# A two-block transformer step: the first mixer's opening units multiply the raw, gain-weighted tokens, and the loads and turns at the start are put in another order

### What is the reference?

```python
def rmsnorm(x, g):
    xf = x.astype(jnp.float32)
    y = xf * lax.rsqrt(jnp.mean(xf * xf, axis=-1, keepdims=True) + EPS)
    return (y * g.astype(jnp.float32)).astype(x.dtype)
...
def even_mixer(xn, w_in, conv_a, pool_w, pool_scale, w_out):
    z = xn @ w_in
    h, gb, gc, u = jnp.split(z, [A_WIDTH, 2 * A_WIDTH, 3 * A_WIDTH], axis=-1)
    y = jnp.concatenate([short_conv_mixer(h, gb, gc, conv_a),
                         pool_mixer(u, pool_w, pool_scale)], axis=-1)
    return y @ w_out
...
    h = x
    for layer in range(DEPTH):
        i = layer // 2
        if layer % 2 == 0:
            h = h + even_mixer(rmsnorm(h, ev_norm_mix[i]), ev_w_in[i], ev_conv_a[i],
                               ev_pool_w[i], ev_pool_scale[i], ev_w_out[i])
...
        h = h + cross_attn(rmsnorm(h, xa_norm[layer]), mem, xa_norm_mem[layer],
                           xa_wq[layer], xa_wkv[layer], xa_wo[layer])
```

### What was edited?

`norm_ev` becomes a `raw_norm`: VectorE multiplies each pair of turned feature chunks by the gain of the norm right behind the copy to `h`, into `memT` as a scratch; units 0 and 1 of the projection multiply these, and their banks are scaled by the inverse root before ScalarE copies them out. The means of squares are taken between the halves of unit 0; the root is spread behind it. The gain of this norm is loaded and turned by itself first. Both halves of x are issued by SyncE, then the first weight block as two loads of 256 columns, one for each unit, each with a semaphore of its own, and the other small rows behind them. TensorE runs ten products of zeros ahead of the first turns and ten behind the turns of x. The small rows are turned between the halves of unit 1, the memory behind unit 1. `m_tok` and `counts` lie elsewhere. The memory's means of squares and root come two units later.

```diff
@@ -297,9 +297,9 @@
         CPAD = C_CONV // 2
         cpad = z.rearrange("p a t -> p (a t)")[:, 0:KD * (T + 2 * CPAD)].rearrange("p (k t) -> p k t", k=KD)
         x_tok = z.rearrange("p a t -> p (a t)")[:, 0:TC * D].rearrange("p (c d) -> p c d", c=TC)
-        m_tok = z.rearrange("p a t -> p (a t)")[:, TC * D:2 * TC * D].rearrange("p (c d) -> p c d", c=TC)
+        m_tok = kT.rearrange("p a t -> p (a t)").rearrange("p (c d) -> p c d", c=TC)
         rows = att[:, 0:ROW_TILES * P].rearrange("p (n d) -> p n d", n=ROW_TILES)
-        counts = kT[:, 0:4, :]
+        counts = vtok.rearrange("p c d -> p (c d)")[:, 4 * P:4 * P + 4 * T].rearrange("p (g t) -> p g t", g=4)
         pool_w = vtok.rearrange("p c d -> p (c d)")[:, 0:4 * P].rearrange("p (g d) -> p g d", g=4)
         memn = sq
         conv_out = att[:, 1032:1032 + 4 * T].rearrange("p (k t) -> p k t", k=4)
@@ -674,10 +674,10 @@
             sum_of(st)
             return st
 
-        def raw_norm(h_at, raw):
+        def raw_norm(h_at, raw, bank=None):
 
             even = count(evened, 2)
-            st = norm(h_at, freed=(evened, even + 2))
+            st = norm(h_at, freed=(evened, even + 2), bank=bank)
             st.even, st.raw, st.raws, st.begun = even, raw, count(raw_ready, 4), None
             return st
 
@@ -816,10 +816,12 @@
         ROUND_BANKS, RESULT_BANKS = ((0, 1, 2), (3, 6, 7)), (4, 5)
 
 
-        turn_fills = [fill_turn((h_ready, count(h_ready, 1) + 1)) for _ in range(4)]
-        norm_ev = norm(4)
-        col_fills = [fill_turn((cols_ready, i + 1)) for i in range(2)]
-        turn_fills += [fill_turn((h_ready, count(h_ready, 1) + 1)) for _ in range(4)]
+        turn_fills = [fill(bank, (h_ready, count(h_ready, 1) + 1)) for bank in (4, 6, 2, 3)]
+        mix_col_fill = fill(1, (cols_ready, 1))
+        norm_ev = raw_norm(4, memT, 5)
+        col_fills = [fill(bank, (cols_ready, i + 2)) for i, bank in enumerate((6, 4))]
+        turn_fills += [fill(bank, (h_ready, count(h_ready, 1) + 1)) for bank in (6, 4, 6, 4)]
+        turn_at[0] = 3
         EV_BLOCKS = (3, 0, 2, 1)
         ev_in = linear(A["ev_w_in"][0], 0, 4 * A_W, proj_ready, starts=[A_W * i for i in EV_BLOCKS])
         norm_mem = norm(8, False, freed=(mem_scaled, 4), bank=5)
@@ -1343,6 +1345,7 @@
             for i, name in enumerate(("pos_k", "pos_v")):
                 r0 = ROW_AT[name] % P
                 SMALL.append((rows[r0:r0 + CMP_L, ROW_AT[name] // P, half], A["od_cmp_pos_2"][0, i]))
+        MIX_ROW = SMALL.pop(0)
         N_ROWS = len(SMALL)
         EARLY = [(counts, counts_dram), (pool_w, A["ev_pool_w"][0].rearrange("g c d -> c g d"))]
         LATE = [(b2v[:], b2[1:2, :]),
@@ -1357,6 +1360,8 @@
                       (router2[:, l, :, EG:], A["moe_we_2"][l].rearrange("(k p) n -> p k n", p=P))]
         N_EARLY, N_LATE, ROWS_BY_SP = len(EARLY), len(LATE), N_ROWS // 2
         rows_landed = sem("rows_landed")
+        mix_row_landed = sem("mix_row_landed")
+        first_unit_landed = sem("first_unit_landed")
 
 
         block_ = ctx.enter_context(nc.Block())
@@ -1381,10 +1386,16 @@
                     dst, src = place if isinstance(place, tuple) else place(expert)
                     sp.dma_start(dst, src).then_inc(slot_landed[b.slot], 16)
 
-            sp.dma_start(x_tok[:, 0, :], A["x"][0][0:P, :]).then_inc(tokens_landed, 16)
+            for c in range(TC):
+                sp.dma_start(x_tok[:, c, :], A["x"][0][c * P:(c + 1) * P, :]).then_inc(tokens_landed, 16)
+            sp.dma_start(*MIX_ROW).then_inc(mix_row_landed, 16)
+            first_at = A_W * EV_BLOCKS[0]
+            for u, landing in enumerate((first_unit_landed, slot_landed[blocks[0].slot])):
+                dst, src = col_load(A["ev_w_in"][0], first_at + u * T, T, u * T)(blocks[0])
+                sp.dma_start(dst, src).then_inc(landing, 16)
             for dst, src in SMALL[:ROWS_BY_SP]:
                 sp.dma_start(dst, src).then_inc(rows_landed, 16)
-            for i in range(SLOTS):
+            for i in range(1, SLOTS):
                 load(i)
             for dst, src in LATE:
                 sp.dma_start(dst, src).then_inc(late_landed, 16)
@@ -2322,8 +2333,13 @@
                     pe.wait_ge(more_added, 4 * len(MORE) + 1)
 
 
+            pe.wait_ge(ones_set, 3)
+            for _ in range(10):
+                nc.tensor.matmul(PSB[IDLE_BANK], no_bits, zero_row, start=True, stop=True)
             pe.wait_ge(ident_landed, 16)
-            pe.wait_ge(ones_set, 3)
+            pe.wait_ge(mix_row_landed, 16)
+            nc.tensor.transpose(open_bank(mix_col_fill)[:, 0:KD], rows[0:KD, 0, :], ident[0:KD, 0:KD])\
+                .then_inc(bank_full[mix_col_fill.b], 1)
             pe.wait_ge(tokens_landed, 32)
 
             def turn_tokens(i, f):
@@ -2337,25 +2353,34 @@
 
             for i in range(4):
                 turn_tokens(i, turn_fills[i])
-            pe_norm(norm_ev)
-            pe.wait_ge(rows_landed, 16 * N_ROWS)
-            for i, f in enumerate(col_fills):
-                ps = open_bank(f)
-                for t in range(4 * i, min(4 * i + 4, ROW_TILES)):
-                    n = ROW_FILL[t]
-                    mm = nc.tensor.transpose(ps[:, (t % 4) * P:(t % 4) * P + n], rows[0:n, t, :], ident[0:n, 0:n])
-                mm.then_inc(bank_full[f.b], 1)
-
-            pe.wait_ge(mem_landed, 16)
-            for i in range(4, 8):
-                turn_tokens(i, turn_fills[i])
+
+            def turn_rows():
+
+                pe.wait_ge(rows_landed, 16 * N_ROWS)
+                for i, f in enumerate(col_fills):
+                    ps = open_bank(f)
+                    for t in range(4 * i, min(4 * i + 4, ROW_TILES)):
+                        n = ROW_FILL[t]
+                        mm = nc.tensor.transpose(ps[:, (t % 4) * P:(t % 4) * P + n], rows[0:n, t, :], ident[0:n, 0:n])
+                    mm.then_inc(bank_full[f.b], 1)
+
+            for _ in range(10):
+                nc.tensor.matmul(PSB[IDLE_BANK], no_bits, zero_row, start=True, stop=True)
             for i, (b, u, f) in enumerate(ev_in.units):
-                if u == 0:
+                if i == 0:
+                    pe.wait_ge(first_unit_landed, 16)
+                elif i == 1 or u == 0:
                     landed(b)
-                unit(b, u, f, xn, normed(norm_ev) if i == 0 else None)
                 if i == 1:
+                    unit(b, u, f, norm_ev.raw, None, turn_rows)
+                    pe.wait_ge(mem_landed, 16)
+                    for j in range(4, 8):
+                        turn_tokens(j, turn_fills[j])
+                else:
+                    raw_unit(norm_ev, i, b, u, f)
+                if i == 3:
                     pe_mean_squares(norm_mem, 0)
-                if i == 3:
+                if i == 5:
                     spread_root(norm_mem)
                 if i == 6:
                     pe.wait_ge(small_landed, 16 * N_EARLY)
@@ -3040,30 +3065,33 @@
 
 
             act.dma_start(ident, consts_dram[:, 0:P]).then_inc(ident_landed, 16)
-            act.dma_start(x_tok[:, 1, :], A["x"][0][P:T, :]).then_inc(tokens_landed, 16)
+            act.wait_ge(ones_set, 1)
+            nc.scalar.activation(roots[:, 2, 0:TC], ones[:, 0:TC], ACT.Sqrt)
             for dst, src in SMALL[ROWS_BY_SP:]:
                 act.dma_start(dst, src).then_inc(rows_landed, 16)
+            squares(norm_ev, h)
             act.dma_start(m_tok, A["mem"][0].rearrange("(c p) d -> p c d", p=P)).then_inc(mem_landed, 16)
             act.dma_start(const[:, P:], consts_dram[:, P:]).then_inc(const_landed, 16)
             for dst, src in EARLY:
                 act.dma_start(dst, src).then_inc(small_landed, 16)
-            squares(norm_ev, h)
             root(norm_ev)
+            copy_unit(ev_in, lambda i: z[:, 4 * EV_BLOCKS[0]:4 * EV_BLOCKS[0] + 2, :], 0, of=norm_ev)
             for i, f in enumerate(col_fills):
                 full(f)
                 for t in range(4 * i, min(4 * i + 4, ROW_TILES)):
-                    n = ROW_FILL[t]
-                    ins = nc.scalar.copy(cols[:, t * P:t * P + n], PSB[f.b][:, t % 4 * P:t % 4 * P + n])
+                    n, had = ROW_FILL[t], KD if t == 0 else 0
+                    ins = nc.scalar.copy(cols[:, t * P + had:t * P + n], PSB[f.b][:, t % 4 * P + had:t % 4 * P + n])
                 ins.then_inc(cols_ready, 1)
-
-            act.wait_ge(cols_ready, 2)
+            copy_unit(ev_in, lambda i: z[:, 4 * EV_BLOCKS[0] + 2:4 * EV_BLOCKS[0] + 4, :], 1, of=norm_ev)
+
+            act.wait_ge(cols_ready, 3)
             nc.scalar.activation(cs[:], col("c_2", 0, KD), ACT.Silu).then_inc(scalar_step, 1)
             act.wait_ge(xn_ready, norm_ev.xn + KD)
             squares(norm_mem, memT)
-            for n in range(len(ev_in.units)):
+            for n in range(2, len(ev_in.units)):
                 at = 4 * EV_BLOCKS[n // 2] + 2 * (n % 2)
                 copy_unit(ev_in, lambda i: z[:, at:at + 2, :], n)
-                if n == 1:
```

(9 more changed lines are left out.)

### What does the profiler show before the change?

How to read it: one execution, slowest core, us unless ns; L and a number is a source line. 1 busy time by engine, 2 the same in 40 slices (tenths; PEclk the granted TensorE clock), 3 DMA queues, 4 the chain that set the end, 5 groups by cost and what they waited for, 6 DMA issues and landing times.

```text
span 2220.7 us, 31976 instructions
## 1 busy us (share of the span) xinstructions
PE 2162.8 (97%) x13490; PEld 1258.0 (57%) x13490; DVE 726.2 (33%) x1627; ACT 375.7 (17%) x790; POOL 1.2 (0%) x9
## 2 busy tenths in 40 slices
PE   7999999999999999999999999999999999989998
PEld 6877888888588434333333333333577533867533
DVE  4486221229958301010101011101244312465312
ACT  2102100001122211011111011110213311244312
POOL 0000000000000000000000000000000000000000
PEclk9999999999999999999999999999999999999999
DMA  9698246384439799999999999999820499700696
GB/s 337 217 368 327 76 179 238 114 282 155 152 139 372 290 389 374 409 412 408 413 404 410 408 411 409 410 409 409 325 97 1 193 409 387 266 1 1 269 409 255
DMA packets 213708, 640.38 MB, mean 288 GB/s; under 512 B 14619, under 2 KB 30513, under 8 KB 199217
## 3 DMA queue, kind: packets, MB, share of 16 engines
q1 hardware_dynamic: 210908, 633.97, 74.0%
q10 hardware_dynamic: 2645, 4.23, 0.6%
HBM read 637.11 MB, written 1.05 MB: 287 GB/s over the span
## 4 chain that ended last, share of the span: by engine, by line
PE 88%; DVE 7%; DMA 2%; ACT 1%; SPq 1%; issue 1%; ACTq 0%; DVEq 0%
PE bank L1870 21%; PE bank L1487 15%; PE bank L2019 10%; PE bank L1793 7%; PE bank L1915 4%; PE bank L1807 3%; PE bank L1566 3%; DVE att L4077 3%; PE bank L1969 3%; PE bank L1907 3%; PE bank L1555 2%; PE bank L2088 1%; PE bank L1502 1%; PE bank L1982 1%; DVE att L3679 1%; PE bank L2005 1%
## 5 line engine op out<-in xcount | busy, mean ns | idle before, releaser
L1870 PE MATMUL bank<-ring,xn 128*32 128x512 f32 (+1 forms) x3424 | 441.6, 593 | 0.1
L1487 PE MATMUL bank<-xn,ring 128*128 128x256 f32 x1408 | 310.0, 381 | 0.8 <-ACT xn L3100 0.8
L1870 PEld LDWEIGHTS bank<-ring,xn 128*32 128x32 f32 (+1 forms) x3424 | 133.1, 114 | 283.0 <-issue 281.2
L1487 PEld LDWEIGHTS bank<-xn,ring 128*128 128x128 f32 x1408 | 267.8, 191 | 38.7 <-issue 2.5
L2019 PE MATMUL bank<-ring,att 128*32 128x512 f32 x1824 | 201.0, 593 | 1.3 <-ACT att L2878 1.3
L3594 DVE TENSOR_TENSOR sq<-att,bank 32x512 f32<-32x512 f32 (+1 forms) x65 | 44.6, 686 | 392.9 <-ACT att L2889 391.5
L1793 PE MATMUL bank<-xn,ring 128*128 128x256 f32 x640 | 138.9, 379 | 0.0
L2019 PEld LDWEIGHTS bank<-ring,att 128*32 128x32 f32 x1824 | 58.9, 110 | 135.1 <-issue 135.1
L1793 PEld LDWEIGHTS bank<-xn,ring 128*128 128x128 f32 x640 | 121.6, 190 | 16.5
L2889 ACT ACTIVATE att<-bank 64x512 f32<-64x512 f32 (+1 forms) x115 | 67.8, 590 | 348.5 <-PE bank L1870 283.5
L2878 ACT COPY att<-bank 128x384 f32<-128x384 f32 (+1 forms) x72 | 31.4, 436 | 487.5 <-PE bank L2005 334.1
(11 more groups left out here) (442 smaller groups left out, 2199.1 us busy)
## 6 DMA issues: line engine op xcount, KB each, us to landing
ring<-od_moe_gu SPq DMA_DIRECT2D x196, 1024.0 KB, 15.0
ring<-od_moe_down SPq DMA_DIRECT2D x49, 2048.0 KB, 16.4
ring<-ada_w SPq DMA_DIRECT2D x24, 2048.0 KB, 8.0
ring<-moe_w_gate SPq DMA_DIRECT2D x32, 1024.0 KB, 18.2
ring<-moe_w_up SPq DMA_DIRECT2D x32, 1024.0 KB, 18.0
ring<-moe_w_down SPq DMA_DIRECT2D x16, 2048.0 KB, 21.0
z<-od_moe_gu SPq DMA_DIRECT2D x28, 1024.0 KB, 13.8
ring<-ev_w_in SPq DMA_DIRECT2D x10, 2048.0 KB, 19.6
```

Of the source, the lines that this page charges most:

```text
L1487: mm = nc.tensor.matmul(ps[:, c * T:(c + 1) * T], kblk(b)[:, k, u * T + c * P:u * T + (c + 1) * P], x[:, k, :], start=k == 0, stop=k == KD ...
L1870: mm = nc.tensor.matmul(PSB[r.fill.b][j * w:(j + 1) * w, :], xn[:, k, st.at + at:st.at + at + w], rows_[:, half, c * WBLK:(c + 1) * WBLK], ...
```

### How fast was the old version?

| | before |
|---|---|
| median of three runs | 2224.07 us (2223.38 to 2224.77) |
| profiled execution, its own time | 2222.8 us |
| span of the profiled execution | 2220.7 us |
| PE busy (share of the span) | 2162.8 us (97%) |
| PEld busy | 1258.0 us (57%) |
| DVE busy | 726.2 us (33%) |
| ACT busy | 375.7 us (17%) |
| mean DMA rate | 288 GB/s |
| chain that ended last | PE 88%, DVE 7%, DMA 2% |

### What was expected?

TensorE was taken as the bound. Unit three at 12.2 + 6.96 + 0.79 + 6.96 + 1.20 + 3.65 = 31.8 us gave 43.30 - 0.79 - 31.8 = 10.7 us saved; 2213.5 us predicted, range 2209.5 to 2217.5.

### Faster or slower?

Run time went down by 0.6%.

The changed kernel takes 2210.18 us (median of five runs, 2207.05 to 2212.79) against 2223.38 us (five runs, 2221.98 to 2224.77): 13.2 us less, a ratio of 0.994 (95% interval 0.9925 to 0.9954). The span of the profiled execution is 2208.3 us; before it was 2220.7 us.

What follows compares the result with a forecast made beforehand.

Steps and rivals of the forecast that it cites:

- its serial part lies under them: Start of the kernel: the first two units run before the norm is known, hiding its serial part; no TensorE work removed.
- the sums to end about when the first half unit does: VectorE's adds of squares, 2.14 us, end about with the first half unit; if later, a microsecond or two is lost.
- the third unit's start: Input projection: the third unit starts at 31.8 us instead of 43.30; allowing 0.79 us for memory mean squares, 10.7 us saved.
- x's turn: First TensorE work: turning x starts at 6.23 us and takes 3.65 us, ending near 9.9 us.
- The ten products of zeros behind it: TensorE after the turn of x: ten zero products take 2.38 us, ending near 12.2 us.
- Unit 0 with its means: First projection unit: 6.96 us at full clock, plus 0.79 us of mean squares inside it.
- The rows: Turning the small rows inside the second unit: 1.20 us.
- the memory: Turning the memory before unit three: about 3.65 us, as x did.
- The fear of the clock: First two units: clock at 0.50 throughout and a late first half block give about 2227 us; slower had chance 0.02.
- That the gain reaches the end: Whole kernel: TensorE hardly stops after its first projection matmul and later slices have idle queues, so time saved should reach the end.

### Why was the prediction right in sign and range, and what its sum had wrong?

**The main cause.** The change gains 13.2 us because TensorE's first projection product, that of unit 0, the first of the projection's units, moves from 26.85 to 10.35 us, 16.50 us earlier. Of these, 4.88 us are given back as work that now stands inside or behind the first two units, by the trace after: a 0.39 us wait for the sums, 1.05 us of mean squares, 0.22 us for the root's spread, 0.52 us for the rows and 2.70 us for the memory (26.63 to 29.33 us, with its waits for VectorE). And 1.55 us come back since the products of the two units are faster: 15.67 us before (26.85 to 42.52), with a granted clock of 0.50 between 25 and 30 us, and 14.12 us now (3.62, 3.56, 3.46 and 3.48). 16.50 - 4.88 + 1.55 = 13.17 us, against 13.19 us measured at the first product of the output projection. That gain travels to the end nearly whole (12.49 us are left at the last products compared).

**No single part made it.** Unit 0 starts when the last of three things is there, as the runs with one of them undone show: tokens that it may multiply, its weights, and a TensorE that isn't waiting for the small rows. With any one of the three undone, and the other two kept, unit 0 started at almost the same time: at 16.61 us without the raw multiplication, at 16.29 us with the first block whole and behind the rows, at 17.10 us with the rows turned in front. The losses at the output projection were 4.43, 7.08 and 6.91 us; with the 2.75 us that the products of zeros are worth they add up to 21.2 us, more than the whole 13.19: each part is worth the most when the others are there.

**The mechanism was told too narrowly.** The prediction said that the first two units now run before the norm is known, so that its serial part lies under them. That is true in the trace (sums, means and root fall between 12.2 and 18.96 us, beside unit 0), but it was the only gain that the prediction named, though its sum also moved the rows and the memory. Multiplying the normed tokens again, with all else kept, gave back only 4.43 of the 13.19 us at the output projection (2215.29 us, 5.1 us over the changed kernel and 7.1 us under the kernel before in the same series). Unit 0 then started 6.26 us later, but its wait for the sums, the means and the root's spread (1.66 us in the changed kernel) no longer stood inside or behind it. What the old order had cost was more than the norm; the chain of the kernel before:

```profile
17.84 0.43 PE bank L1602 x2
18.26 0.85 PE bank L1597 x2
19.12 0.81 PE bank L2346 x4
...
19.95 0.92 ACT cols L3056 x5
...
21.36 2.83 DVE xn L3407 x7
...
24.24 2.82 PE bank L2334 x12
```

The root was spread at 18.26 us; then two products of zeros ran (0.85), the rows were turned (0.81) and copied (0.92), the normed tokens written (3.1) and the memory turned (2.82), before unit 0 could start. With this order changed in the old kernel, and the gain loaded first for it, unit 0 started at 19.92 us, when its weights landed, and the output projection came 5.45 us earlier, though the median time of ten runs fell by only 1.2 us (2222.18 against 2223.42); why is open.

**The path off TensorE was passed over.** ScalarE's squares began at 11.76 us before, behind load issues until 10.46 us and a table load of 1.28 us. In the changed kernel the table comes at 1.19 us and the squares start at 7.88 us. The forecast's sum held no term for that. It did expect the sums to end about when the first half unit does, and they ended at 14.30 us, 0.39 us of wait behind a half that ended at 13.97; before, with squares from 11.76 us, the sums ended at 15.10 us. No run undid the early table and the early squares by themselves, so their share is not shown. A second table load, 1.28 us at 13.96 us before, is gone: the square-root table, loaded first, serves the squares too. That functions are loaded in named sets is what the Trainium skill says on the page "ScalarE: Activation LUTs" (Table sets: the hidden batching unit); the trace agrees, with one load fewer. That two functions in different sets are one load of 1283 ns apart is what the Trainium skill says on the page "ScalarE activation tables: per-element evaluation and per-set limits" (What a function is on this engine); the trace agrees, with 1.28 us for each load.

**Terms of the sum that were off.** The forecast added up the turn of x, ten products of zeros, two units, the means, the rows and the memory, and so put the third unit's start at 31.8 us; it came at 29.33. x's turn was priced at the 3.65 us that the old trace shows, and took 1.97 us. The ten products of zeros behind it took 2.32 us (2.38 forecast). Unit 0 with its means took 8.61 us (10.35 to 18.96) against 7.75 forecast: 0.39 us of wait for the sums, 1.05 us of means instead of 0.79, and 7.18 us for its two halves instead of 6.96. The rows took 0.52 us on the chain against 1.20, the memory 2.70 against 3.65. The three turns (x, the rows, the memory) were the step that failed: I took as price what TensorE had shown in slower stretches: x's 3.65 us, used for the memory too, came behind an idle stretch and at about half rate, and the 1.20 us of the rows fell into 5 us with a mean granted clock of 0.66. They made it 3.3 us too dear; the 0.86 us of unit 0 and 0.22 us for the root, which the sum left out, went the other way, and that these errors partly cancelled was luck. So was a part of x's 1.97 us: in the kernel with the first block whole and behind the rows, x took 3.67 us behind the same products of zeros. Why is not known.

**The fear of the clock did not come true.** The prediction's way to the slower side was a granted clock of 0.50 through both units and a first half block that lands late, held unlikely because products of zeros stand in front. The granted clock was recorded as 1.00 throughout the first 60 us, the halves of the two units took 3.46 to 3.62 us, and the half block landed at 10.0 us, 0.35 us before unit 0. The products of zeros have a part in that: without them x's turn took 3.67 us again and the first 16 products 5.69 instead of 3.62 us, and the kernel took 2213.34 us. But they do not secure it: with all of them kept, the first 16 products took 5.41 us where TensorE had been idle for 3.40 us before them (first block late), and 4.76 us where it had been idle for 5.05 us and then turned the rows (rows in front of unit 0). And zeros alone, in front of the old kernel, moved the output projection by only 0.64 us.

**That the gain reaches the end** was right: 13.19 us at the output projection, 13.17 us at the convolution near 555 us, 12.49 us at the last stage. The 0.7 us between are lost in the middle and late stages; which of them lose it is not shown. One, near 1580 us, ran with a mean granted clock of 0.87 against 0.91 before over 40 us. Such stretches differ between executions: the old kernel with zeros in front had 1.00 there, and its one run came out 4.5 us shorter than its start explains.

### What carries over to other kernels?

When several things stand in front of the first real product (data, weights, turns of other data, a scale), list when each of them lets go, and move all the late ones together: here three of them each held the start at 16 to 17 us by itself. Moved alone in the old kernel, the order brought 5.45 of the 13.19 us at the output projection and the zeros 0.64; the raw multiplication alone and the early load alone were not run there. Price moved work by the rate of the place to which it goes, not by the rate that it had behind an idle stretch (here 1.97 us instead of 3.65 for the turns of x). And measure a change at the start of a long program at the first stage behind it, since late stages add microseconds of their own from run to run.

### What did the runs show of the hardware that was not expected?

The column of the granted clock does not show every slow stretch. Before the change it reads 1.00 between 5 and 10 us, yet the 16 turns of x took 3.65 us there, against 1.97 us behind ten products of zeros in the changed kernel; without zeros it reads 1.00 between 10 and 15 us while 16 products of unit 0, begun at 11.68 us, took 5.69 us instead of 3.62. Two rows at 1.00:

```profile
10.00:15.00 5.00, 4.29 (x13) 1.00 0.88 247
```

```profile
10.00:15.00 5.00, 4.61 (x25) 3.71 (x23) 4.15 (x9) 1.26 (x2) 0.00 (x0) 1.00 1.02 275
```

The first is the changed kernel without its products of zeros, TensorE alone: 13 products in 4.29 us busy. The second is the changed kernel, all engines: 25 in 4.61 us. The counts mix products of several shapes, so like is compared with like only in the 5.69 and 3.62 us for the same 16 products. The Trainium skill, "TensorE: Matmul & The Clock Gate" (What's actually happening), has TensorE at 1.2 GHz, half of its 2.4, by default when it has been idle; the doubled durations agree with that, and the same page warns (Seeing it yourself) that the recorded clock events have been seen to be unreliable, which these rows bear out.
